# Weight sums of two MLPs on one core: adding transfers from GpSimd's queue in place of loads and VectorE additions

## The chip, the core and the metric

The kernel runs on one core of a Trainium2 chip. The metric is the device time of one execution in microseconds (us). The engines are called TensorE (PE; its weight loads are listed as PEld), VectorE (DVE), ScalarE (ACT), GpSimd (POOL) and SyncE (SP), which here issues the transfers.

## The reference

One inference step of a two-layer decoder, in fp32, for a prompt of 1024 tokens and a group of 8 x 8 sample tokens that share all weights. Layer 0 mixes an mLSTM and three dilated attentions, layer 1 is a sliding-window attention; the mixers are not touched here. Behind each mixer stands an MLP with a residual and a layer norm, and this is what the change works in:

```python
D_MODEL = 1024;  D_FF = 4 * D_MODEL
def sq_relu_mlp(x, w_up, w_down):
    return jnp.square(jax.nn.relu(x @ w_up)) @ w_down
...
xp = layer_norm(ALPHA * xp + sq_relu_mlp(xp, w_up[layer], w_down[layer]), ln2_g[layer], ln2_b[layer])
xs = layer_norm(ALPHA * xs + sq_relu_mlp(xs, w_up[layer], w_down[layer]), ln2_g[layer], ln2_b[layer])
```

## The kernel before

**Products and units.** Each matmul of the MLP is done by seven products of quadrants instead of eight (Strassen's scheme). The table `PRODUCTS` gives for each number which quadrants of the left and right operand are added or subtracted first, and into which quadrants of the result the product goes. On the way up the weights are the left operand, on the way down the right one; `product(q)` puts the weights' part into `w` as (first quadrant, second quadrant or None, sign). `UP_ORDER = (4, 2, 5, 3, 1, 7, 6)` and `DN_ORDER = (3, 4, 1, 5, 2, 7, 6)` are the orders in time. The hidden width is worked in two halves ("chunks"), each up and then down, and each product is cut into four units: 7 x 2 x 2 x 4 = 112 units `u` per MLP. Unit 0 of the first half has its twin in unit 56 of the second, unit 8 in unit 64, unit 11 in unit 67. The first MLP runs from about 1113 to 1790 us of the span, the second from 2212 to 2904 us.

**The weights' path.** For unit `u`, SP loads 128 x 1024 weights (512 KB) into one of five slots, `f_W_raw` (L2686), and, where the product has two weight quadrants, the second quadrant into one of three slots `f_b` (`load_second`, L2907). DVE adds or subtracts the two in place (`w_sum`, L3309). ACT rounds the sum to `f_W_hi` (`w_rounded`, L3123), DVE makes the rest `f_W_lo` (`w_rest`, L3298), and PE multiplies in three passes, high by high, low by high, high by low (`up_unit`, L3019; `down_unit`, L3048). The other operand goes the same way through four slots `f_R_raw`, `f_R_hi`, `f_R_lo` (sums at L3322 and L3330, casts at L3151, rests at L3343); on the way up in the second half its quadrants, and their second ones, come back from memory (`xT_f`). Five of the seven products have two weight quadrants each way: 5 x 4 x 2 x 2 = 80 units per MLP. Three of these five are plain additions (2, 5 and 1 on the way up, 1, 7 and 6 on the way down), two are differences.

**The order.** Every engine runs a list of steps `s`, and works for later units in it. SP loads unit `u = s + 4` in step `s`, once PE has finished unit `s - 1`; DVE's sum of unit `u` is in step `u - 3`, ACT's cast too, DVE's rest in step `u - 2`, PE's matmuls in step `u`. Each engine takes its instructions in the order written, so a wait holds everything behind it. ACT also has the copies and signs of finished products from PSUM (L3174), the relu, the square (L3185), the R casts and, at steps 8 and 16 of each half, two copies `f_hs` of the sample tokens' sums (L3201). PE's sample matmuls (L3000, L3001) of unit 8 wait for the first two of those copies, since they reuse the PSUM bank:

```python
if rel(u) == 8:
    pe.wait_ge(s_copied, 4 * pr.chunk + 2)
```

Behind the last product, DVE folds the sample rows (L3431) after everything else in its queue, and then the layer norm runs over nine tiles. POOL does two memsets in an MLP and nothing else.

**Semaphores.** A stage's semaphores are handed back when it is done, and cleared by SP at the start of a later stage that uses them. SP clears those that the first stages leave in the second attention, ahead of its loads there (L422).

Of the kernel before, what the change touches and what calls it, by code (L numbers as in the profile page):

```python
# [11 lines left out]
ALU = mybir.AluOpType  # L12
# [2578 lines left out]
UNITS = 4 * 7 * 2 * 2  # L2591
SPAN = UNITS // 2
QUADRANTS = ((2, 1), (1, 1), (2, 2), (1, 2))
W_SLOTS, R_SLOTS, B_SLOTS = 5, 4, 3
# [4 lines left out]
def product(q):  # L2599

    chunk, i = divmod(q, 14)
    number = UP_ORDER[i] if i < 7 else DN_ORDER[i - 7]
    a, b, dests = PRODUCTS[number]
    return Product(chunk, i < 7, number, *((a, b) if i < 7 else (b, a)), dests)
# [84 lines left out]
def mlp(nc, env, name, cfg, tiles):  # L2689
# [5 lines left out]
    def sem(nm):  # L2695
        return env["sems"].enter_context(nc.semaphore(f"{name}_{nm}"))
# [32 lines left out]
        return u % SPAN  # L2729

    def w_summed(u):
        return product(u // 4).w[1] is not None

    def r_summed(e):
        return product(ENTRIES[e].q).moving[1] is not None
# [29 lines left out]
    for q in range(UNITS // 4):  # L2765
        pr = product(q)
# [62 lines left out]

    w_loaded = cfg["w_loaded"]  # L2830
    b_loaded = [sem(f"b_loaded{i}") for i in range(B_SLOTS)]
    r_loaded = [sem(f"r_loaded{i}") for i in range(R_SLOTS)]
    w_high, w_low, r_high, r_low = (sem(x) for x in ("w_high", "w_low", "r_high", "r_low"))
    worked, halfway = sem("worked"), sem("halfway")
# [32 lines left out]
    def w_arrived(u):  # L2867
        s, before = w_loaded[u % W_SLOTS]
        return s, 16 * (before + u // W_SLOTS + 1)

    def r_count(e):
        return sum(16 for x in range(e + 1) if x % R_SLOTS == e % R_SLOTS and ENTRIES[x].load is not None)
# [27 lines left out]
    def emit(block):  # L2900
        @block.sync
        def _(sp):
            def load_second(key, src):
                b = B_AT[key]
                if b >= B_SLOTS:
                    sp.wait_ge(*summed.done(LENT[b - B_SLOTS]))
                sp.dma_start(second[b % B_SLOTS][:, :], src).then_inc(b_loaded[b % B_SLOTS], 16)  # L2907

            def stored_x(side, m):
                l, half = side  # L2910
                return x_store[half - 1, :, (4 * (l - 1) + 2 * m) * 512:(4 * (l - 1) + 2 * m + 2) * 512]

            if cfg["x_loaded"]:
                env["sems"].clear_spent(sp)
            for s in range(-4, UNITS):
                u = s + 4
                if u < UNITS:
                    pr = product(u // 4)
                    if s >= 1:
                        sp.wait_ge(worked, s)  # L2920
                    if u >= cfg["given"]:
                        load_w(sp, cfg, tiles, u)
                    if pr.w[1] is not None:
                        load_second(("w", u), w_block(cfg, pr.up, pr.chunk, pr.w[1], u % 4))
                if s == 0:
                    for half in range(2):
                        sp.wait_ge(t_out, (2, 5)[half])
                        sp.wait_ge(t_out2, (2, 4)[half])
                        sp.dma_start(x_store[half], xT_raw[half].rearrange("p k t -> p (k t)")).then_inc(x_stored, 16)
                    sp.dma_start(xs_store, hs[:, 4:12, :].rearrange("p k t -> p (k t)")).then_inc(x_stored, 16)  # L2930
                for e in LOADED.get(s, ()):
                    en = ENTRIES[e]
                    side, other, _ = product(en.q).moving
                    if e == 8:
                        sp.wait_ge(x_stored, 48)
                    if r_free(e):
                        sp.wait_ge(worked, r_free(e))
                    sp.dma_start(r_raw[e % R_SLOTS][:, :], stored_x(side, en.m)).then_inc(r_loaded[e % R_SLOTS], 16)
                    if other is not None:
                        load_second(("r", e), stored_x(other, en.m))  # L2940
                if s == 36:
                    sp.wait_ge(sop_low, 3)
                    sp.wait_ge(x_stored, 48)
                    sp.dma_start(hs[:, 4:12, :].rearrange("p k t -> p (k t)"), xs_store).then_inc(xs_loaded, 16)
                if s == UNITS - 6:
                    sp.wait_ge(*summed.done(("r", FIRST_ENTRY[LAST] - 1)))
                    sp.dma_start(gb, cfg["g"].to_broadcast([P, D])).then_inc(gb_loaded, 16)
                    sp.dma_start(bb, cfg["b"].to_broadcast([P, D])).then_inc(gb_loaded, 16)
            for i, m in enumerate(ORDER):
                sp.wait_ge(out_ready.sem, out_ready.done(i))  # L2950
                sp.dma_start(cfg["out"](m), acc[m][0:rows_of(m), :]).then_inc(stored[i // 5], 16)
                if i == 6:
                    sp.wait_ge(stored[0], 16 * 5)
                    cfg["prefetch"](sp)
            if cfg["ends"]:
                sp.wait_ge(stored[0], 16 * 5)
                sp.wait_ge(stored[1], 16 * 4)
# [151 lines left out]
        def _(act):  # L3109
# [8 lines left out]
            def w_rounded(u):  # L3118
                if w_summed(u):
                    act.wait_ge(*summed.done(("w", u)))  # L3120
                else:
                    act.wait_ge(*w_arrived(u))
                nc.scalar.copy(w_hi[u % W_SLOTS][:, :], w_raw[u % W_SLOTS][:, :]).then_inc(w_high, 1)  # L3123

            def r_source(e):
# [149 lines left out]
        @block.gpsimd  # L3275
        def _(pool):
            pool.memset(acc8[NS:2 * NS, :], 0.0).then_inc(cleared, 1)
            pool.wait_ge(cleared, 1)
            pool.memset(eps[:, :], EPS).then_inc(cleared, 1)

        @block.vector
        def _(dve):
# [228 lines left out]
def program(nc, a, o):  # L3511

    with ExitStack() as ctx:
# [3 lines left out]
        def sem(nm):  # L3517
            return ctx.enter_context(nc.semaphore(nm))
# [33 lines left out]
        w_in = a["w_in_ab"][0]  # L3552
        const_loaded = sem("const_loaded")
        copied = sem("copied")
        env = {"cst": cst, "const": a["const"], "sems": ctx, "const_loaded": const_loaded, "spent": None}
        w_sems = {}

# [28 lines left out]

        m_ranges = [(a, b - a) for a, b in m_parts]
        for g in range(NG):
            w_sems[f"g{g}"] = [sem(f"w_g{g}_{c}") for c in range(3)]
        w_sems["m"] = [sem(f"w_m{c}") for c in range(len(m_ranges))]  # L3590
        mlstm(nc, env, dict(
            x=a["xT"][0], raw=m_raw, low=m_low, xT_lo=m_xT_lo, parts=m_parts, w_sems=w_sems["m"], bias=a["b_gate_ab"][0:1, :], out=mix,
            C_p=o[2][0, 0], C_s=o[3][0], n_p=o[4][0, 0], n_s=o[5][0], m_p=o[6][0, 0], m_s=o[7][0],
# [38 lines left out]
            return dict(rate=rate, mask="m_pair" if rate == 16 else "m_dil", rope=a["rope"][g], out=og[g], kv_tiles=("last", "odd", "all")[g],  # L3632
                        kv_rows=kv_rows, spread=spread, store_sample=store_sample, copy_sample=copy_sample)

        wo_sem0 = sem("wo_loaded0")

        def prefetch_wo0(sp):
            sp.dma_start(w_group[:, :, :], a["w_out_ab"][0].rearrange("(k p) n -> p k n", p=P)).then_inc(wo_sem0, 16)
# [36 lines left out]
        def windowed():  # L3675
            out_p = o[14][0, 0].rearrange("s x h d -> s x (h d)")
            out_s = o[15][0].rearrange("b s x h d -> b s (x h d)")
            cache = a["cache_swa_kv"][0]
            def spread(sp, i, par):
                v = cache.rearrange("(b two) s x h d -> two b s (x h d)", two=2)  # L3680
                sp.dma_start(out_s.rearrange("(b two) s c -> two b s c", two=2)[par, i, 0:P - TD, :], v[par, i, TD:P, :])\
                    .then_inc(copied, 16)

            def store_sample(sp, qk, v, s):
                sp.dma_start(zs_c[:, 0:(HC + KVC) * DH], qk[0:NS, 0:(HC + KVC) * DH]).then_inc(s, 16)
                sp.dma_start(zs_c[:, (HC + KVC) * DH:(HC + 2 * KVC) * DH], v[0:NS, :]).then_inc(s, 16)

            def copy_sample(sp):

                sp.dma_start(out_s[:, P - TD:P, :], zs_c.rearrange("(b t) c -> b t c", t=TD)[:, :, HC * DH:(HC + 2 * KVC) * DH])\  # L3690
                    .then_inc(copied, 16)

            attention(nc, env, "c", [dict(
                rate=1, mask="m_swa", rope=a["rope"][0], out=mixT_c, kv_tiles="last",
                kv_rows=lambda i, par, which: [out_p[:, which, :]], spread=spread, store_sample=store_sample, copy_sample=copy_sample)],
                dict(heads=HC, qw=HC * DH, kw=KVC * DH, sinks=a["sinks_c"][0:1, :], x_tiles=None, x=x_mid[1][0:SEQ, :],
                     xs=x_mid[1][SEQ:SEQ + NS, :], w_sems=[w_sems["c"]], out_norm=True, x_given=[w_group[:, n, :] for n in range(2)],
                     chunks=[(2 * KVC * DH, [("qk", HC * DH, KVC * DH), ("v", 0, KVC * DH)]), (512, [("qk", 0, 512)]), (512, [("qk", 512, 512)])],
                     slots=c_slots, prefetch=None, follow=projection, x_stored=[(f_sems[0][0], 16 * 5), (f_sems[0][1], 16 * 4)],
                     load_chunk=lambda sp, g, c, dst: load_chunk(sp, dst, c, "c", c_ranges, a["w_in_c"][0])))  # L3700
# [6 lines left out]
                                          "h", "acc8", "hs", "hn", "sop", "small"))  # L3707
        key_stack = ExitStack()
        keys = key_stack.enter_context(nc.sbuf_tensor("sample_keys", [P, 9, WB], F32))
        x_loaded = [sem(f"x_loaded{i}") for i in range(3)]  # L3710

        def load_acc(sp, n):
            rows, dst = (P, w_group[:, n, :]) if n < NT else (NS, f0_tiles["acc8"][0:NS, :])
# [12 lines left out]
        def projection(psum, banks):  # L3726
# [4 lines left out]
                g=a["ln1_g"][1:2, :], b=a["ln1_b"][1:2, :], mlp_tiles=f1_tiles,  # L3731
                mlp=lambda: feed_forward(mlp, 1, f1_tiles, x_loaded=None, prefetch=lambda sp: None)), psum, banks)

        windowed()
        front.close()

# [56 lines left out]
```

## Time and profile before

| | |
|---|---|
| time, median of 3 runs | 2931.08 us (2930.93 to 2932.1) |
| profiled execution | 2933.86 us |
| its span in the trace | 2932.1 us |
| PE busy | 2734.4 us, 93% |
| DVE busy | 1958.9 us, 67% |
| ACT busy | 1212.5 us, 41% |
| POOL busy | 41.8 us, 1% |
| mean granted TensorE clock | 0.966 |

The span is the time from the first to the last recorded instruction; the profiled execution's time is 1.8 us more. A stage's limit is not read from these shares, which mix attention, projections and MLPs, but from the stretches, the waits and the single instructions in the section of rows below. "Granted clock" is the TensorE clock that the throttle gave, 1.00 being full speed.

### The profile page before, as it was taken

The numbers are of one execution on the slowest core, as the hardware profiler recorded it, in microseconds if no ns is written. First come the engines' busy times: TensorE is split into PE (matmuls) and PEld (weight loads), VectorE is DVE, ScalarE is ACT, GpSimd is POOL, SyncE is SP. The second block draws the span as 40 slices with busy tenths as digits, with TensorE's granted clock in tenths as the row PEclk, the third lists the DMA queues.
The fourth block names the chain that finished last, engine by engine and source line by source line (L and its number), as shares of the span: only waits on it lengthen the run. The fifth ranks groups of instructions, "written<-read, shape, count | busy, mean of one in ns | idle before, by whom it ended". The sixth has DMA issues, their size and how long they took to land. (4 is left out here: it accounts for less than half of the span.)

```text
span 2932.1 us, 40404 instructions
## 1 busy us (share of the span) xinstructions
PE 2734.4 (93%) x15671; PEld 2283.9 (78%) x15671; DVE 1958.9 (67%) x3297; ACT 1212.5 (41%) x2073; POOL 41.8 (1%) x52
## 2 busy tenths in 40 slices
PE   8998899999996979999999995999889999999996
PEld 7997788887884757888888884788777888888884
DVE  5556445445335766788859888676756778858788
ACT  4323234234223335453355435454535453354534
POOL 0000000000000110000000000000000000000000
PEclk9998899999997989999999997999999999999998
DMA  4004412435888964553557434121324553557433
GB/s 160 32 25 116 155 60 100 184 139 188 307 270 299 368 242 184 194 215 119 186 183 263 167 125 168 61 98 47 118 72 180 194 204 117 188 184 258 172 115 133
DMA packets 153420, 483.13 MB, mean 165 GB/s; under 512 B 21336, under 2 KB 36888, under 8 KB 149592
## 3 DMA queue, kind: packets, MB, share of 16 engines
q1 hardware_dynamic: 153240, 480.67, 46.9%
q8 instruction: 120, 1.97, 0.3%
q14 instruction: 60, 0.49, 0.1%
HBM read 434.19 MB, written 102.25 MB: 183 GB/s over the span
## 5 line engine op out<-in xcount | busy, mean ns | idle before, releaser
L3123 ACT CAST f_W_hi<-f_W_raw 128x1024 fp32r<-128x1024 f32 x224 | 235.2, 1052 | 470.9 <-DVE f_W_raw L3309 447.1
L3019 PE MATMUL f_ps<-f_R_hi,f_W_hi 128*128 128x512 f32 x896 | 353.5, 395 | 9.2 <-DVE f_R_lo L3343 9.2
L3019 PE MATMUL f_ps<-f_R_lo,f_W_hi 128*128 128x512 f32 x896 | 352.4, 393 | 0.0
L3019 PE MATMUL f_ps<-f_R_hi,f_W_lo 128*128 128x512 f32 x896 | 352.1, 393 | 0.0
L3048 PE MATMUL f_ps<-f_W_hi,f_R_hi 128*128 128x512 f32 x896 | 350.7, 391 | 1.1 <-DVE f_R_lo L3343 1.1
L3048 PE MATMUL f_ps<-f_W_lo,f_R_hi 128*128 128x512 f32 x896 | 350.6, 391 | 0.0
L3048 PE MATMUL f_ps<-f_W_hi,f_R_lo 128*128 128x512 f32 x896 | 349.5, 390 | 0.0
L3298 DVE TENSOR_TENSOR f_W_lo<-f_W_raw,f_W_hi 128x1024 fp32r<-128x1024 f32 x224 | 273.1, 1221 | 33.7 <-ACT f_W_hi L3123 33.7
L3355 DVE TENSOR_TENSOR f_h<-f_h,f_ps 128x1024 f32<-128x1024 f32 x128 | 153.3, 1218 | 155.7 <-PE f_ps L3001 107.3
L3019 PEld LDWEIGHTS f_ps<-f_R_hi,f_W_hi 128*128 128x128 f32 x896 | 169.5, 189 | 44.0 <-issue 9.6
L3048 PEld LDWEIGHTS f_ps<-f_W_hi,f_R_hi 128*128 128x128 f32 x896 | 168.1, 188 | 41.9 <-issue 1.9
L3019 PEld LDWEIGHTS f_ps<-f_R_hi,f_W_lo 128*128 128x128 f32 x896 | 169.5, 189 | 37.4
L3309 DVE TENSOR_TENSOR f_W_raw<-f_W_raw,f_b 128x1024 f32<-128x1024 f32 x160 | 195.1, 1219 | 5.1 <-DMA f_b<-in_w_up 5.1
L3048 PEld LDWEIGHTS f_ps<-f_W_hi,f_R_lo 128*128 128x128 f32 x896 | 168.2, 188 | 37.0
L3048 PEld LDWEIGHTS f_ps<-f_W_lo,f_R_hi 128*128 128x128 f32 x896 | 168.2, 188 | 36.3
L3019 PEld LDWEIGHTS f_ps<-f_R_lo,f_W_hi 128*128 128x128 f32 x896 | 169.6, 189 | 34.3
L3151 ACT CAST f_R_hi<-f_R_raw 128x1024 fp32r<-128x1024 f32 x128 | 134.7, 1052 | 139.1 <-DVE f_R_raw L3330 108.2
L3343 DVE TENSOR_TENSOR f_R_lo<-f_R_raw,f_R_hi 128x1024 fp32r<-128x1024 f32 x128 | 156.2, 1222 | 13.2 <-ACT f_R_hi L3151 12.4
L759 DVE COPY g_qk<-g_ps_b 128x512 f32<-128x512 f32 (+1 forms) x54 | 37.3, 690 | 172.1 <-PE g_ps_b L589 172.1
L1125 PE MATMUL m_ps_z<-m_w_hi,m_xT_hi 128*128 128x384 f32 (+2 forms) x360 | 128.4, 358 | 13.0 <-DVE m_w_lo L1444 12.9
L1125 PE MATMUL m_ps_z<-m_w_lo,m_xT_hi 128*128 128x384 f32 (+5 forms) x360 | 126.1, 352 | 0.0
L655 ACT COPY g_pT<-g_ps_a 128x512 f32<-128x512 f32 x35 | 20.3, 585 | 253.6 <-PE g_ps_a L534 253.6
(512 smaller groups left out, 5671.5 us busy)
## 6 DMA issues: line engine op xcount, KB each, us to landing
f_W_raw<-in_w_up SPq DMA_DIRECT2D x112, 512.0 KB, 3.6
f_W_raw<-in_w_down SPq DMA_DIRECT2D x112, 512.0 KB, 3.5
f_b<-in_w_up SPq DMA_DIRECT2D x80, 512.0 KB, 4.7
f_b<-in_w_down SPq DMA_DIRECT2D x80, 512.0 KB, 4.5
f_R_raw<-xT_f SPq DMA_DIRECT2D x40, 512.0 KB, 5.8
w_group<-in_w_in_ab SPq DMA_DIRECT2D x9, 2048.0 KB, 10.9
f_b<-xT_f SPq DMA_DIRECT2D x32, 512.0 KB, 6.0
out<-in_cache_dil_kv SPq DMA_DIRECT2D x8, 2016.0 KB
```

The lines of the kernel that those rows point to most:

```text
L655: nc.scalar.copy(dst, bank(*key)[:, 0:cols]).then_inc(banks.free(*key)[0], 1)
L759: last = dve.tensor_copy(dst[0:rows, a:a + w], bank(n, "z", c)[0:rows, at:at + w])
L1125: last = pe.matmul(zbank(par, c)[0:rows_out, 0:W_AT[c]], xp, wp, start=(k == 0 and q == 0), stop=(k == KT - 1 and q == len(passes) - 1))
L3019: last = pe.matmul(out[:, f * 512:(f + 1) * 512], wp[:, ws], xp[:, xs], start=(k == 0 and i == 0), stop=(k == 3 and i == 2))
L3048: last = pe.matmul(out, rp[:, ts], wp[:, ws], start=(starts and k == 0 and i == 0), stop=(stops and k == 1 and i == 2))
L3123: nc.scalar.copy(w_hi[u % W_SLOTS][:, :], w_raw[u % W_SLOTS][:, :]).then_inc(w_high, 1)
L3151: nc.scalar.copy(dst, r_source(e)).then_inc(r_high, 1)
L3298: dve.tensor_tensor(w_lo[i][:, :], w_raw[i][:, :], as32(w_hi[i][:, :]), ALU.subtract).then_inc(w_low, 1)
L3309: dve.tensor_tensor(w_raw[i][:, :], w_raw[i][:, :], other, op).then_inc(summed.sem, 1)
L3343: dve.tensor_tensor(low, src, high, ALU.subtract).then_inc(r_low, 1)
L3355: dve.tensor_tensor(hidden(u, dest), hidden(u, dest), pair_of(use)[:, :], op).then_inc(added.sem, 1)
```

## The change

In the three products of five whose weights are plain additions, the second quadrant is no longer loaded by SP and added by DVE. POOL issues a transfer from memory that adds to what lies in the slot (`accum_op=ALU.add`), after it has waited for SP's load of the first quadrant; ACT's cast waits for that transfer. The five new semaphores `w_added`, one for each slot, count the transfers. Differences stay on DVE. To have the semaphores, those of the first stages that are spent early (`early_sem`) are handed back before the second attention instead of later, and SP clears more of them there: 61 clearings in place of 38.

```diff
     def w_summed(u):
-        return product(u // 4).w[1] is not None
+        return product(u // 4).w[2] < 0
+
+    def w_grown(u):
+        return product(u // 4).w[2] > 0
...
+    w_added = [sem(f"w_added{i}") for i in range(W_SLOTS)]
...
+    def w_complete(u):
+
+        if w_grown(u):
+            return w_added[u % W_SLOTS], 16 * sum(w_grown(v) for v in range(u % W_SLOTS, u + 1, W_SLOTS))
+        return w_arrived(u)
...
-                    if pr.w[1] is not None:
+                    if w_summed(u):
                         load_second(("w", u), w_block(cfg, pr.up, pr.chunk, pr.w[1], u % 4))
...
                 if w_summed(u):
                     act.wait_ge(*summed.done(("w", u)))
                 else:
-                    act.wait_ge(*w_arrived(u))
+                    act.wait_ge(*w_complete(u))
...
             pool.memset(eps[:, :], EPS).then_inc(cleared, 1)
+            for u in range(UNITS):
+                pr = product(u // 4)
+                if w_grown(u):
+                    pool.wait_ge(*w_arrived(u))
+                    pool.dma_start(w_raw[u % W_SLOTS][:, :], w_block(cfg, pr.up, pr.chunk, pr.w[1], u % 4), accum_op=ALU.add)\
+                        .then_inc(w_added[u % W_SLOTS], 16)
...
+        early_sems, early_list = ExitStack(), []
+
+        def early_sem(nm):
+            early_list.append(early_sems.enter_context(nc.semaphore(nm)))
+            return early_list[-1]
...
-        w_sems["m"] = [sem(f"w_m{c}") for c in range(len(m_ranges))]
+        w_sems["m"] = [early_sem(f"w_m{c}") for c in range(len(m_ranges))]
...
+        env["spent"].given.extend(early_list)
+        env["spent"].stack.enter_context(early_sems)
         windowed()
```

(The same replacement of `sem` by `early_sem` is made for `w_sems` of the three groups, for `wo_loaded0` and for `x_loaded`.) With `w_summed` false for these products, their sums also leave the lists `SUMS` and `LENT`, from which DVE's order and the slots of `f_b` are counted.

DVE around steps 7 to 9 of the first MLP. The rows L3309 are the weight sums, L3355 adds a product to the hidden sum, L3298 and L3343 are the rests, L3322 the R sums; before:

```order
L3309 TENSOR_TENSOR f_W_raw<-f_W_raw,f_b 128x1024
L3355 TENSOR_TENSOR f_h<-f_h,f_ps 128x1024
L3343 TENSOR_TENSOR f_R_lo<-f_h,f_R_hi 128x1024
L3298 TENSOR_TENSOR f_W_lo<-f_W_raw,f_W_hi 128x1024
L3309 TENSOR_TENSOR f_W_raw<-f_W_raw,f_b 128x1024
L3355 TENSOR_TENSOR f_h<-f_h,f_ps 128x1024
L3298 TENSOR_TENSOR f_W_lo<-f_W_raw,f_W_hi 128x1024
L3309 TENSOR_TENSOR f_W_raw<-f_W_raw,f_b 128x1024
L3322 TENSOR_TENSOR f_R_raw<-f_h 128x1024 x2
```

The same place after, all lines being 16 further down:

```order
L3371 TENSOR_TENSOR f_h<-f_h,f_ps 128x1024
L3359 TENSOR_TENSOR f_R_lo<-f_h,f_R_hi 128x1024
L3314 TENSOR_TENSOR f_W_lo<-f_W_raw,f_W_hi 128x1024
L3371 TENSOR_TENSOR f_h<-f_h,f_ps 128x1024
L3314 TENSOR_TENSOR f_W_lo<-f_W_raw,f_W_hi 128x1024
L3338 TENSOR_TENSOR f_R_raw<-f_h 128x1024 x2
```

The three sums, of units 9 to 11, are gone, and the rest keeps its order: the R sums stand right behind a weight rest.

DVE at the end of an MLP, the last product's units and the fold of the sample rows (L3431); before:

```order
L3377 TENSOR_TENSOR w_group<-w_group,f_ps 128x2x512 x2
L3298 TENSOR_TENSOR f_W_lo<-f_W_raw,f_W_hi 128x1024
L3343 TENSOR_TENSOR f_R_lo<-f_R_raw,f_R_hi 128x1024
L3309 TENSOR_TENSOR f_W_raw<-f_W_raw,f_b 128x1024
L3330 TENSOR_TENSOR f_R_raw<-f_h 128x1024
L3298 TENSOR_TENSOR f_W_lo<-f_W_raw,f_W_hi 128x1024
L3343 TENSOR_TENSOR f_R_lo<-f_R_raw,f_R_hi 128x1024
L3431 COPY f_h<-f_acc 64x1024
```

The same place after:

```order
L3393 TENSOR_TENSOR w_group<-w_group,f_ps 128x2x512 x2
L3314 TENSOR_TENSOR f_W_lo<-f_W_raw,f_W_hi 128x1024
L3359 TENSOR_TENSOR f_R_lo<-f_R_raw,f_R_hi 128x1024
L3346 TENSOR_TENSOR f_R_raw<-f_h 128x1024
L3314 TENSOR_TENSOR f_W_lo<-f_W_raw,f_W_hi 128x1024
L3359 TENSOR_TENSOR f_R_lo<-f_R_raw,f_R_hi 128x1024
L3447 COPY f_h<-f_acc 64x1024
```

The sum of the last unit is gone; the rests before the fold stay.

POOL in the first MLP, after (before, only the two memsets stood there):

```order
L3287 MEMSET f_acc 64x1024
L3289 MEMSET f_eps 128x1
L3294 DMA f_W_raw<-in_w_up 128x1024 x12
L3294 DMA f_W_raw<-in_w_down 128x1024 x12
L3294 DMA f_W_raw<-in_w_up 128x1024 x12
L3294 DMA f_W_raw<-in_w_down 128x1024 x12
```

Twelve transfers stand for the three products of each half and direction, 48 in an MLP.

## Rows read from the trace of the kernel before

**Rows 1.** Windows: MLP 1, MLP 2, one stretch. Columns in the text below.

```profile
1113.00:1790.00 677.00, 671.18 (x3079) 555.79 (x3080) 528.05 (x469) 310.20 (x324) 0.00 (x0) 0.99 0.51 178
2212.00:2904.00 692.00, 686.78 (x3104) 560.87 (x3104) 534.11 (x483) 314.77 (x333) 0.00 (x0) 1.00 0.50 175
1200.00:1280.00 80.00, 80.00 (x374) 66.91 (x373) 70.86 (x63) 42.29 (x47) 0.00 (x0) 1.00 0.73 261
```

The columns are start:end and length in us, then busy us (and instructions) of PE, PEld, DVE, ACT and POOL, the granted clock, the mean busy share of the DMA engines, and GB/s. The third stretch is one in which R operands are loaded too.

**Rows 2.** PE's waits, whole span: total us, times, longest us.

```profile
PE f_ps L3000 <- ACT f_hs L3201: 8.9, 4, 3.5
PE f_ps L3048 <- DVE f_R_lo L3343: 1.1, 2, 0.9
```

**Rows 3.** Timeline of ACT, unit 8: start, us, [idle before, releaser].

```profile
1167.72 1.03 ACT L3174 ACTIVATE f_h<-f_ps 128x1024 f32<-128x1024 f32 x1
...
1169.94 1.05 ACT L3123 CAST f_W_hi<-f_W_raw 128x1024 fp32r<-128x1024 f32 x1 [1.19 <-DVE f_W_raw L3309]
...
1174.18 1.05 ACT L3201 COPY f_hs<-f_ps 128x512 f32<-128x512 f32 x2
```

**Rows 4.** Timeline of PE, unit 8's sample matmul after its wait.

```profile
1175.28 0.38 PE L3000 MATMUL f_ps<-f_W_hi,f_sop 128*128 128x256 f32 x1 [3.45 <-ACT f_hs L3201]
```

**Rows 5.** DVE's weight sums: line, shape, count, busy us, mean ns, idle before.

```profile
L3309 DVE TENSOR_TENSOR f_W_raw<-f_W_raw,f_b 128x1024 f32<-128x1024 f32 x160 | 195.1, 1219 | 5.1 <-DMA f_b<-in_w_up 5.1
```

**Rows 6.** Transfers: count, KB each, median us from issue to landing.

```profile
f_W_raw<-in_w_up SPq DMA_DIRECT2D x112, 512.0 KB, 3.6
...
f_b<-in_w_up SPq DMA_DIRECT2D x80, 512.0 KB, 4.7
...
f_b<-xT_f SPq DMA_DIRECT2D x32, 512.0 KB, 6.0
...
sp_kT<-in_keysT SPq DMA_DIRECT2D x8, 1024.0 KB, 9.9
```

**Rows 7.** Timeline of SP, the loads of units 11 and 12.

```profile
1160.02 0.33 SPq L2686 DMA_DIRECT2D f_W_raw<-in_w_up  x1
...
1166.41 0.33 SPq L2686 DMA_DIRECT2D f_W_raw<-in_w_up  x1
```

**Rows 8.** Timeline of DVE, the sum of unit 11 and the R sums.

```profile
1168.69 1.22 DVE L3309 TENSOR_TENSOR f_W_raw<-f_W_raw,f_b 128x1024 f32<-128x1024 f32 x1
1169.83 2.35 DVE L3322 TENSOR_TENSOR f_R_raw<-f_h 128x1024 f32<-128x1024 f32 x2
```

**Rows 9.** Timeline, second half: load and cast of unit 67, PE's unit 64.

```profile
1501.78 0.33 SPq L2686 DMA_DIRECT2D f_W_raw<-in_w_up  x1
...
1511.70 1.05 ACT L3123 CAST f_W_hi<-f_W_raw 128x1024 fp32r<-128x1024 f32 x1 [1.20 <-DVE f_W_raw L3309]
...
1514.72 0.39 PE L3000 MATMUL f_ps<-f_W_hi,f_sop 128*128 128x256 f32 x1 [1.13 <-ACT f_hs L3201]
```

**Rows 10.** Timeline, end of the second MLP: units 110 and 111, the fold.

```profile
2870.41 0.33 SPq L2686 DMA_DIRECT2D f_W_raw<-in_w_down  x1
...
2875.89 0.33 SPq L2686 DMA_DIRECT2D f_W_raw<-in_w_down  x1
...
2885.04 1.22 DVE L3309 TENSOR_TENSOR f_W_raw<-f_W_raw,f_b 128x1024 f32<-128x1024 f32 x1
...
2886.30 1.05 ACT L3123 CAST f_W_hi<-f_W_raw 128x1024 fp32r<-128x1024 f32 x1 [4.56 <-DVE f_W_raw L3309]
...
2889.83 0.69 DVE L3431 COPY f_h<-f_acc 64x1024 f32<-64x1024 f32 x1
```

**Rows 11.** Timeline, second attention: SP's load of x, PE's first transpose.

```profile
1835.16 0.35 SPq L422 DMA_DIRECT2D w_group<-x_mid  x1
...
1871.76 1.03 PE L534 MATMUL c_ps_c<-consts,w_group 128*128 128x128 f32 x8
```

**Rows 12.** Windows right after PE's waits in units 8 and 64; columns as [rows 1].

```profile
1175.00:1179.00 4.00, 3.72 (x13) 3.32 (x14) 1.82 (x2) 1.70 (x3) 0.00 (x0) 0.57 0.20 53
...
1514.00:1516.00 2.00, 1.28 (x10) 1.24 (x11) 0.05 (x1) 1.63 (x3) 0.00 (x0) 1.00 0.03 8
```

## What the change should do to the time

> **What bounds the kernel now.** I read the busy time by stretch first. The change touches only the two MLPs, and there TensorE (PE) is busy 671 of 677 us in the first and 687 of 692 us in the second, at the full clock but for short dips, with VectorE (DVE) at 528 and 534 us [rows 1]. So work taken from DVE is worth only what PE waits for DVE, or for somebody whom DVE holds up. The list of PE's waits says how much that is: 8.9 us in four waits of the sample products for ScalarE's copies `f_hs`, and 1.1 us in two waits for `f_R_lo` [rows 2]. The rest of the MLPs is PE back to back. One place is not PE's: behind the last product of each MLP, the layer norm starts when DVE has got through its queue (fold, L3431), and 30 us of norms, stores and, in the second MLP, the end of the program follow from there.
>
> The four waits are one place seen four times: unit 8 of each half of each MLP (units 8 and 64, two of some 3.4 us and two of 1.1). In the first, ScalarE (ACT) does one PSUM copy until 1167.72 + 1.03 = 1168.75, then sits until DVE's weight sum for unit 11 is there, casts it at 1169.94, casts two R operands behind DVE's R sums, squares, and reaches the two `f_hs` copies at 1174.18 [rows 3]; PE, ready at 1175.28 - 3.45 = 1171.83, starts at 1175.28 [rows 4]. Unit 11 belongs to product 5, a plain addition: its sum is one of those that go.
>
> **What goes.** Of 160 DVE sums of 1.219 us [rows 5] 96 go (three of five: products 2, 5 and 1 on the way up, 1, 7 and 6 on the way down, 4 units each, twice, in two MLPs): 117 us of DVE time. PE covers nearly all of it, so I price it at the places above and at nothing elsewhere. SP loses 96 issues of the second operand; they stand behind the load of their own unit, so that load isn't earlier. Bytes from memory are the same.
>
> **What comes.** The sum of unit u is ready when its load has landed, GpSimd (POOL) has woken and issued, and the accumulating transfer has landed. Call that last part A, from the load's landing to the sum's. ACT's cast of u waits for it; behind it in ACT's queue stand the R casts, squares and `f_hs` copies. POOL has nothing else queued. No row of this trace shows an accumulating transfer or one from POOL's queue, so A is bounded by other rows. Below: a plain load of the same 512 KB lands 3.6 us after issue, so A is at least 3.6. Above: 1024 KB lands in at most 9.9 us [rows 6]. Between: the transfer reads two streams of 512 KB. The second operand, issued 0.4 us behind the first load, lands 4.7 us after its own issue, so a second 512 KB adds 4.7 + 0.4 - 3.6 = 1.5 us and A would be 3.6 + 1.5 = 5.1 before anything for POOL's waking and issuing, and before meeting other traffic, which lifted the R operands' second loads to 6.0 us [rows 6]. I take A = 6.0, the row of the same size in company, and keep 3.6 to 9.9.
>
> The Trainium skill (DMA: Bandwidth & Descriptors, "Anatomy of one DMA") fits a transfer from GpSimd's queue as 2.0 us plus bytes over 436 GB/s. For one stream of 512 KB that is an estimate of 3.2 us, for two 4.4, which would put this change in the first rival below. No run here shows it yet, and the plain load of this trace, at 3.6, is already over the one-stream figure.
>
> **The four waits.** Unit 11's load is issued at 1160.02 [rows 7] and lands at 1163.62; the sum lands at 1163.62 + A. Before, the cast started at 1169.94, so the break-even is A = 6.3. The gain cannot pass 1.14 us, the step from the sum's start to the R sum's in DVE's queue (1168.69 to 1169.83) [rows 8], reached at 1168.75, A = 5.1. Unit 67 is alike: load at 1501.78, cast at 1511.70 after 1.20 idle, PE's wait 1.13 [rows 9]; break-even 1511.70 - 1501.78 - 3.6 = 6.3, full gain at 5.1. With A = 6.0: four times 0.3 = 1.2 us gained.
>
> **The two tails.** The last weight block, unit 111, is loaded at 2875.89; DVE sums it at 2885.04, ACT casts it at 2886.30, the R cast and `f_R_lo` follow, then the fold at 2889.83 [rows 10]. After: 2875.89 + 3.6 + 6.0 = 2885.5, so ACT's cast, and all behind it, is 0.8 us earlier. The bound is the removed pass, 1.14; break-even A = 6.8. Everything behind is a chain of norms on DVE, so it shifts whole; the first MLP's tail is built alike. Two times 0.8 = 1.6 us. The 1.1 us of PE's waits for `f_R_lo` lies inside and is not counted again.
>
> **Side edits.** Five more semaphores and the ones made "early" are cleared by SP in the second attention, 23 clearings more than 38. SP's next work is its load of x at 1835.16, and PE first transposes that tile at 1871.76 [rows 11]: 36 us cover 23 clearings, so I price them at nothing. No row prices one; without that cover they would stand on the path once.
>
> **Sum.** In us, for A over 5.7: 4 x (A - 6.3) + 2 x (A - 6.8); at 6.0, -1.2 - 1.6 = -2.8. The profiled execution took 2933.86 with a span of 2932.1, so 2929.3 of span; off the median of the runs, 2931.08, it is 2928.3. A measurement of this kernel can tell about 0.2% from no change, 5.9 us: the sum is inside it for A from 5.5 to 7.4.
>
> **Rivals.**
> - *The sum lands before ACT asks* (A up to 5.1). Then 4 x 1.14 + 2 x 1.14 = 6.8 us go. The clock may add to it: after the wait of 3.45 us PE ran at a granted clock of 0.57 for 4 us, which is the lower level for most of that stretch, and after the wait of 1.13 at 1.00 [rows 12]; four us at 0.57 of full speed lose 4 x 0.43 = 1.7 us. Whether a wait of 2.3 us still brings it, these rows don't say: 0 to 3.4 us more. 2921 to 2924. For it: the engines are idle between loads at half their time, share 0.51 [rows 1]. Against: 5.1 leaves nothing for POOL.
> - *Slower: the accumulated block takes the place of DVE's sum as what ACT waits for, and comes later.* It decides from A = 6.5. At 9.9: 4 x 3.6 = 14.4, tails 2 x 3.1 = 6.2, and the waits of units 64, now 4.7 us, dip the clock too, 2 x 1.7 = 3.4: 24 us, 2955. At 8: 9 to 13 us, 2940 to 2944. For it: two transfers now stand in a row where they ran side by side, the next unit's load is issued 6.4 us after the last [rows 7] and meets the accumulation, and beside the R loads the share is 0.73 already [rows 1]. 
> - *Slower: the engines run out.* In the last eight units of each MLP every block is accumulated. A unit takes 5.5 us there, the step between SP's loads at 2870.41 and 2875.89 [rows 10]; a load fills 1.5 of it. From 4 us of occupation per accumulation the queue grows; at 8 us by 4 us a unit, 32 us in eight, less some 10 of lead: 22 a layer, 2975. At the two-stream price of 3.0 us it can't happen.
> - That the change doesn't do what it says is out: the order of instructions has 96 transfers on POOL and 64 sums left on DVE.
>
> **How the numbers follow.** Forecast (A 5.5 to 7.4, 2928.3, its own range 2925 to 2937): 0.43. On time: 0.26. Late: 0.26. Engines run out: 0.05. Faster by over 0.2% 0.26, within 0.2% 0.43, slower 0.31. The range 2920 to 2955 takes in A from 3.6 to 9.9 with the clock's bonus and leaves out some 0.15.
>
> **What would show it.** Right: about 64 rows of the sum on DVE, its busy time in each MLP down by some 58 us, and PE's busy time the same. A is read from the transfer's issue-to-landing row for POOL's queue, about 6 us less POOL's waking. ACT's cast of unit 11 should start within half a us of before, and PE's waits for `f_hs` total 7 to 9 us. If these fall to 4 us, A was near 5; if they pass 11 us, the second rival holds. The fold should come 0.5 to 1.1 us earlier against the last load. Wrong would be a PE wait at a place not named here, for `f_W_lo` above all, or longer DVE passes beside POOL's work.

## The result and the profile after

| | before | changed |
|---|---|---|
| time, median of 4 runs | 2931.01 us (2930.92 to 2932.1) | 2957.18 us (2952.35 to 2962.15) |
| profiled execution, span | 2932.1 us | 2956.0 us (2957.78 us of time) |

The ratio is 1.0088, with an interval of 1.0076 to 1.01: the change makes the kernel 26 us slower. The forecast was 2928.3 with a range up to 2955. All times of several runs are medians; of the ten runs of experiment 6 one took 4608.9 us at a granted clock of 0.55 and does not enter its ratio.

Where the 23.9 us between the two spans lie is read from the first and last matmul of each MLP on the two traces. The first MLP began at 1113.39 before and 1117.41 now (+4.0), took 682.2 us before and 687.9 now (+5.7); from its last matmul to the first of the second MLP it took 417.0 and 416.1 (-0.9); the second MLP took 691.1 and 706.2 (+15.1). All these are counted from start to start. Behind the start of the last matmul both kernels have 28.4 us. The 4.0 us ahead of the first MLP lie before any adding transfer; the first experiment deals with them.

The busy times of the changed kernel, from the page, and its two MLPs in windows (columns as in [rows 1]):

```profile
PE 2739.4 (93%) x15671; PEld 2286.9 (77%) x15671; DVE 1851.1 (63%) x3201; ACT 1207.0 (41%) x2073; POOL 125.0 (4%) x148
...
1117.00:1794.00 677.00, 667.14 (x3054) 552.12 (x3055) 472.45 (x415) 301.49 (x316) 40.63 (x47) 0.99 0.63 179
2221.00:2913.00 692.00, 676.89 (x3044) 552.82 (x3044) 469.45 (x413) 301.59 (x315) 40.68 (x47) 0.99 0.61 174
```

DVE lost what it was to lose, 528 to 472 us in the first MLP [rows 1], and in the same 677 us PE has 4 us less of work done. The DMA engines are busier, 0.63 against 0.51, for the same GB/s. The groups that answer to [rows 2, 5, 6]: PE's waits, DVE's sums, GpSimd's issues and the transfers.

```profile
PE f_ps L3010 <- ACT f_hs L3211: 19.4, 4, 7.3
...
PE f_ps L3058 <- DVE f_R_lo L3359: 3.3, 4, 1.4
...
PE f_ps L3048 <- ACT f_hn L3211: 2.4, 1, 2.4
```

```profile
L3325 DVE TENSOR_TENSOR f_W_raw<-f_W_raw,f_b 128x1024 f32<-128x1024 f32 x64 | 78.0, 1218 | 0.0
...
L3294 POOL DMA_DIRECT2D f_W_raw<-in_w_up x48 | 41.6, 867 | 473.3 <-DMA f_W_raw<-in_w_up 473.3
```

```profile
f_W_raw<-in_w_up SPq DMA_DIRECT2D x112, 512.0 KB, 4.6
f_W_raw<-in_w_down SPq DMA_DIRECT2D x112, 512.0 KB, 3.6
f_W_raw<-in_w_up POOLq DMA_DIRECT2D x48, 512.0 KB, 6.9
f_W_raw<-in_w_down POOLq DMA_DIRECT2D x48, 512.0 KB, 6.0
```

The waits for `f_hs` are the same four as before, grown from 8.9 to 19.4 us, and a fifth has come, 2.4 us for `f_hn` behind unit 17. The adding transfers land 6.9 and 6.0 us (medians) after GpSimd starts to issue them, which includes its 0.87 us; and the plain loads of the way up, untouched by the diff, now take 4.6 us where they took 3.6 [rows 6].

How that looks at the worst place, unit 64 of the second MLP. This timeline shows SP, POOL, ACT and PE around the sum of unit 67 (start, us, [idle before, releaser]):

```profile
2619.22 0.86 POOL L3294 DMA_DIRECT2D f_W_raw<-in_w_up  x1 [6.12 <-DMA f_W_raw<-in_w_up]
...
2619.79 0.33 SPq L2686 DMA_DIRECT2D f_W_raw<-in_w_up  x1
...
2626.75 0.86 POOL L3294 DMA_DIRECT2D f_W_raw<-in_w_up  x1 [6.67 <-DMA f_W_raw<-in_w_up]
...
2636.10 1.04 ACT L3133 CAST f_W_hi<-f_W_raw 128x1024 fp32r<-128x1024 f32 x1 [5.91 <-DMA f_W_raw<-in_w_up]
...
2638.01 1.05 ACT L3211 COPY f_hs<-f_ps 128x512 f32<-128x512 f32 x2
...
2639.12 0.58 PE L3010 MATMUL f_ps<-f_W_hi,f_sop 128*128 128x256 f32 x1 [7.32 <-ACT f_hs L3211]
```

The first row is the adding transfer of unit 66. The load of unit 67 is issued 0.6 us behind it, and GpSimd wakes on its landing 7.0 us later instead of 3.6. The adding transfer of unit 67 then meets SP's loads of a weight block and two R operands, issued at 2626.34 to 2627.18, and its sum is there 9.35 us after GpSimd woke. From load to cast it takes 16.3 us, where the same way took 10.1 in the kernel before:

```profile
2606.21 0.33 SPq L2686 DMA_DIRECT2D f_W_raw<-in_w_up  x1
...
2616.29 1.05 ACT L3123 CAST f_W_hi<-f_W_raw 128x1024 fp32r<-128x1024 f32 x1 [0.91 <-DVE f_W_raw L3309]
...
2619.31 0.38 PE L3000 MATMUL f_ps<-f_W_hi,f_sop 128*128 128x256 f32 x1 [1.09 <-ACT f_hs L3201]
```

In the changed kernel PE waits 7.32 us for a copy that stands behind that cast, and then runs slowly, as it did before in unit 8 [rows 12]:

```profile
2639.00:2643.00 4.00, 3.88 (x13) 3.50 (x14) 1.77 (x2) 1.49 (x3) 0.00 (x0) 0.50 0.16 39
```

The granted clock is 0.50 for these 4 us, the lower of its two levels, after a wait of 7.32 us; before, with a wait of 1.09 us there, this place ran at full speed (0.38 us for its first sample matmul, against 0.58 now).

### The profile page after: what moved, and what is told of

Same layout as the page of the kernel before. It is cut to its first block and busy times, and to the rows that moved or that the text cites. A ratio compares the mean times of both kernels' runs of the same rounds, so it can differ in the third digit from the quotient of the medians.

```text
span 2956.0 us, 40235 instructions
## 1 busy us (share of the span) xinstructions
PE 2739.4 (93%) x15671; PEld 2286.9 (77%) x15671; DVE 1851.1 (63%) x3201; ACT 1207.0 (41%) x2073; POOL 125.0 (4%) x148
## 3 DMA queue, kind: packets, MB, share of 16 engines
q0 software_dynamic: 13824, 50.34, 10.1%
## 5 line engine op out<-in xcount | busy, mean ns | idle before, releaser
L1125 PE MATMUL m_ps_z<-m_w_hi,m_xT_hi 128*128 128x384 f32 (+2 forms) x360 | 128.3, 358 | 13.4 <-DVE m_w_lo L1444 13.4
L3010 PE MATMUL f_ps<-f_W_hi,f_sop 128*128 128x256 f32 (+1 forms) x360 | 108.1, 321 | 19.4 <-ACT f_hs L3211 19.4
```

The costliest lines, as they stand in the source:

```text
L1125: last = pe.matmul(zbank(par, c)[0:rows_out, 0:W_AT[c]], xp, wp, start=(k == 0 and q == 0), stop=(k == KT - 1 and q == len(passes) - 1))
L3010: pe.matmul(out, both, w_hi[w][:, cols], start=first, stop=False)
```

## The experiments

**1. The side edits alone.** The semaphores stay as in the changed kernel; every second quadrant is loaded by SP and summed by DVE.

```diff
-        return product(u // 4).w[2] < 0
+        return product(u // 4).w[1] is not None and not w_grown(u)
...
-        return product(u // 4).w[2] > 0
+        return product(u // 4).w[2] > 0 and False
```

> The change's side edits alone: the new and the early semaphores and their clearing stay, the second quadrants go back to SP's loads and VectorE's sums. Theory (the late sums cost all of it): 2931, within 6 us of before, PE's waits for f_hs 8.9 us in total. Rival (the side edits cost part: the first MLP began 4.0 us later in the changed kernel's profile, before any adding transfer): 2935, with the first up matmul of the first MLP at about 1117 instead of 1113.

Measured: 2936.02 us against 2934.5 for the kernel before on the same chip, ratio 1.0006 (0.9997 to 1.0016): no difference. The first up matmul of the first MLP begins at 1112.69, and PE's wait for the copies is as before:

```profile
PE f_ps L3010 <- ACT f_hs L3211: 9.0, 4, 3.5
```

So the 4.0 us ahead of the first MLP are not the price of the side edits, and the rival falls. Other traces of kernels with the same side edits say so too: experiments 2, 3 and 9 begin the first MLP at 1111.97, 1110.03 and 1111.72, the changed kernel once more (experiment 10) at 1115.58. What makes this start vary is not known. On this chip the kernel before itself runs from 2929 to 2940 us; each comparison below is with runs of the kernel before on the chip of that experiment.

**2. Product 5 back on DVE.**

```diff
-        return product(u // 4).w[2] > 0
+        return product(u // 4).w[2] > 0 and not (product(u // 4).up and product(u // 4).number == 5)
```

(As in experiment 1, and in all the following kernels with fewer adding transfers, `w_summed` takes the others.)

> The changed kernel, but the sums of product 5 on the way up (units 8 to 11 and 64 to 67) are VectorE's again. Theory (what is paid is the late sum in front of the f_hs copies): the steps of the profile at units 8, 9, 10, 64 and 65, 0.5 + 0.5 + 3.6 + 8.4 = 13 us, go, so 2944, with PE's waits for f_hs back near 9 us in total; the wait behind unit 17 and the later tails stay. Rival (transfers run out everywhere, so the loss only moves): over 2952.

Measured: 2945.47 us, 1.0034 (1.002 to 1.0047). PE's waits:

```profile
PE f_ps L3010 <- ACT f_hs L3211: 8.9, 4, 3.5
...
PE f_ps L3048 <- ACT f_hn L3211: 5.5, 2, 3.0
PE f_ps L3058 <- DVE f_R_lo L3359: 5.1, 4, 2.6
```

The four waits are back at 8.9 us, and with 16 of 96 transfers gone half of the loss is: 1.0034 against 1.0068 for the changed kernel (experiment 10). What stays is the wait behind unit 17, here in both MLPs, and the tails, as expected. The rival, a loss that only moves to other waits, doesn't hold: those of `f_hn` and `f_R_lo` grew from 5.7 us in the changed kernel's trace to 10.6, and half of the loss is gone all the same.

**3. The changed kernel with the copies ahead of the cast.** ACT's loop runs `sample_steps(s)` before `w_rounded(s + 3)` in steps 8 and 16 of each half.

```diff
+                if s > 0 and s % SPAN in (8, 16):
+                    sample_steps(s)
                 if s + 3 < UNITS and s != -2:
                     w_rounded(s + 3)
...
-                if s > 0:
+                if s > 0 and s % SPAN not in (8, 16):
                     sample_steps(s)
```

> The changed kernel with one move on ScalarE: in steps 8 and 16 of each half the two f_hs copies stand before the weight cast instead of behind it. Theory (the sum's lateness reaches PE only through ScalarE's order): the waits for f_hs and f_hn (21.8 us) shrink below 4 and the clock dips with them, 2957 - 18 to 25 = 2932 to 2939, and no new wait for f_W_lo above 2 us. Rival (the transfers fall behind PE's pace): the waits turn up as PE waiting for f_W_lo, 2950 or more.

Measured: 2931.26 us, 0.9993 (0.998 to 1.0005): against the kernel before all of the loss is gone by one move on ACT, with every adding transfer in place.

```profile
PE f_ps L3058 <- DVE f_R_lo L3361: 4.8, 4, 2.7
PE f_ps L3010 <- ACT f_hs L3211: 2.7, 3, 1.1
```

No wait for `f_W_lo` has come in. The transfers keep PE's pace; it was the order on ACT that carried most of a late sum to PE. What they still cost, the next experiment shows.

**4. The same move in the kernel before.**

> The kernel before with the same move of the f_hs copies. Theory: the 8.9 us of PE's waits for f_hs go and with them one or two clock dips of 1.7 us, 2931 - 9 to 12 = 2919 to 2922. Rival (PE then waits for the weight cast that now stands behind the copies, or for the next thing): 2927 or more.

Measured: 2921.95 us, 0.9955 (0.9938 to 0.9971). No wait for `f_hs` is left. ACT in unit 8 of the first MLP: the copies, then the cast of unit 11, which starts 1.3 us behind them:

```profile
1170.69 1.07 ACT L3201 COPY f_hs<-f_ps 128x512 f32<-128x512 f32 x2
1171.99 1.05 ACT L3123 CAST f_W_hi<-f_W_raw 128x1024 fp32r<-128x1024 f32 x1 [0.23 <-DVE f_W_raw L3311]
```

This version beats both kernels. It also shows that the third is not a success of the adding transfers: with the same move, they cost 9 us (2931.3 against 2922.0). The waits for `f_R_lo`, 1.1 us here and 4.8 there, and for `f_hs`, none here and 2.7 there, are the larger part of it.

**5. A plain load from GpSimd's queue.** POOL's transfer goes into `f_b` without adding, and DVE adds (the edits that give DVE back these sums and the waits for them are left out below).

```diff
...
-                    pool.dma_start(w_raw[u % W_SLOTS][:, :], w_block(cfg, pr.up, pr.chunk, pr.w[1], u % 4), accum_op=ALU.add)\
+                    b = B_AT["w", u]
+                    if b >= B_SLOTS:
+                        pool.wait_ge(*summed.done(LENT[b - B_SLOTS]))
+                    pool.dma_start(second[b % B_SLOTS][:, :], w_block(cfg, pr.up, pr.chunk, pr.w[1], u % 4))\
...
```

> The changed kernel, but GpSimd's transfer is a plain load of the second quadrant into f_b, issued at the same place (after the wait for the first quadrant), and VectorE adds again. It parts the price of adding from that of GpSimd's queue. Theory (adding makes the transfer long: GpSimd's queue held the engines 3.1 us per transfer where a plain load held them 1.4): the plain transfer lands 4 to 5 us after its issue instead of 6.9 and 6.0. Rival (the queue itself is slow): still 6 us or more. The time of this kernel, with the sum on VectorE behind the transfer, is between 2935 and 2955.

Measured: 2941.85 us, 1.0031 (1.0021 to 1.0041). The transfers of POOL's queue, and what that queue took of the engines' time here and in the changed kernel (packets, MB, share of 16 engines):

```profile
f_b<-in_w_up POOLq DMA_DIRECT2D x48, 512.0 KB, 3.8
f_b<-in_w_down POOLq DMA_DIRECT2D x48, 512.0 KB, 3.9
...
q0 software_dynamic: 13824, 50.34, 5.4%
```

```profile
q0 software_dynamic: 13824, 50.34, 10.1%
```

From the same queue a plain load lands in 3.8 to 3.9 us, near the 3.6 of SP's [rows 6]; an adding one takes 5.4 to 5.5 where only every second unit has one (experiment 9) and 6.0 to 6.9 in the changed kernel. So it is the adding that makes it long, and its company that makes it longer. Per transfer the engines are held 0.054 x 2940.0 / 96 = 1.65 us by the plain form and 0.101 x 2956.0 / 96 = 3.1 us by the adding one. The rival falls. The kernel still loses 8 us: its waits for `f_hs` are the 8.9 us of before, but those for `f_R_lo` are 7.3 us where they were 1.1.

**6. Copies ahead, last product on DVE.** As experiment 3, with `w_grown` only for `u < UNITS - 4`.

> The f_hs copies ahead of the cast, and the last product of each MLP summed by VectorE as before; the other sums by adding transfers. Theory (what is left of the loss with the copies moved, 2931.3 against 2922.0, is the late sum in front of the last fold): PE's waits for f_R_lo fall from 4.8 to near 1.1 us, 2924 to 2927. Rival (it is transfers in each other's way all along): 2930 or more.

Measured: 2928.03 us, 0.9976 (0.9966 to 0.9986), in place of 2931.26; PE's waits for `f_R_lo`:

```profile
PE f_ps L3058 <- DVE f_R_lo L3361: 1.6, 2, 1.4
```

The wait for `f_R_lo` goes, as expected, and 3 us with it. The time is 1 us above the range given, 6 above experiment 4. Its trace has waits that experiment 4 lacks, all at units whose sums or whose neighbours' sums are transfers: 3.3 us at units 19 and 20 and 0.9 at unit 52. The profile names no releaser for two of them ("issue"):

```profile
PE f_ps L3029 <- issue: 2.6, 2, 1.5
...
PE f_ps L3058 <- DVE w_group L3395: 0.9, 1, 0.9
```

Whether the rest of the 6 us is the transfers' or the spread of the runs isn't shown.

**7. Copies ahead, adding only where no copy and no fold follows.** As experiment 3, with products 2 (up), 1 and 7 (down) alone.

> The f_hs copies ahead of the cast, and adding transfers only for products 2 (up), 1 and 7 (down), which stand in front of no f_hs copy and no fold. Theory (a late sum is free where units of lead cover it, and VectorE's time saved there is worth nothing, since PE covers it): 2922 within 3 us, as with the copies moved alone. Rival (the adding transfers slow all others): 2928 or more. Rival (VectorE's time is worth something): under 2918.

Measured: 2922.77 us, 0.9961 (0.9947 to 0.9975), as experiment 4. 48 sums (58 us) taken off DVE gain nothing, and 48 adding transfers cost nothing where units of lead cover them. Both rivals fall.

**8. The traffic without the wait.** The transfers add into a spare tile, each behind the landing of the last, and ACT casts the first quadrant at once; the second quadrants of the plain additions are missing in the result. The spare tile is the third slot of `f_b`, so DVE's sums have two.

```diff
-                    act.wait_ge(*w_complete(u))
+                    act.wait_ge(*w_arrived(u))
...
-                    pool.dma_start(w_raw[u % W_SLOTS][:, :], w_block(cfg, pr.up, pr.chunk, pr.w[1], u % 4), accum_op=ALU.add)\
+                    pool.dma_start(sink[:, :], w_block(cfg, pr.up, pr.chunk, pr.w[1], u % 4), accum_op=ALU.add)\
...
```

> The changed kernel with the adding transfers aimed at a spare tile, one after the other, and ScalarE casting the first quadrant as soon as that is loaded; the second quadrants of the plain additions are thereby left out of the result. The traffic and GpSimd's work stay, the wait for the sum is gone, and VectorE's sums too. Theory (the price is the wait alone): 2922 to 2930, with PE's waits for f_hs at 8.9 - 4.6 = 4 to 5 us. Rival (the traffic is the price): 2945 or more.

Measured: 2926.06 us, 0.998 (0.9971 to 0.999).

```profile
PE f_ps L3010 <- ACT f_hs L3211: 4.5, 2, 2.3
```

```profile
f_b<-in_w_up POOLq DMA_DIRECT2D x48, 512.0 KB, 6.5
f_b<-in_w_down POOLq DMA_DIRECT2D x48, 512.0 KB, 5.7
```

The transfers are nearly as long as in the changed kernel (6.9 and 6.0), and the loss is gone: the price is ACT's wait for them. Whether the traffic has a small price of its own isn't shown, since no run has this kernel without it. With neither wait nor DVE sum in front, the copies' waits halve, as the forecast's 1.14 us a place said.

**9. Every second unit.** `w_grown` only for odd units, so that unit 11, 67, 19 and 111 keep their adding transfer and the unit ahead of each has none; ACT's order is as in the changed kernel.

```diff
-        return product(u // 4).w[2] > 0
+        return product(u // 4).w[2] > 0 and u % 2 == 1
```

> The changed kernel with adding transfers only for every second unit (the odd ones, units 11, 67, 19 and the last one, 111, among them); the units between are VectorE's again. Theory (the sums are late above all because the first quadrant's load is issued within 1.1 us of the adding transfer of the unit before and lands 5 to 7 us after its issue instead of 3.6): the loads land in 3.6 to 4.5 us again, and unit 67 of the second MLP needs 10 to 12 us from load issue to cast instead of 16.3, PE's waits for f_hs total 9 to 12 us, 2935 to 2942. Rival (the adding transfer by itself is too long): waits for f_hs of 15 us or more, 2946 or more.

Measured: 2933.39 us, 0.9999 (0.9989 to 1.0008), a little faster than expected. Unit 67 of the second MLP, the same rows as above:

```profile
2602.76 0.33 SPq L2686 DMA_DIRECT2D f_W_raw<-in_w_up  x1
...
2606.69 0.86 POOL L3294 DMA_DIRECT2D f_W_raw<-in_w_up  x1 [11.96 <-DMA f_W_raw<-in_w_up]
...
2612.24 1.06 ACT L3133 CAST f_W_hi<-f_W_raw 128x1024 fp32r<-128x1024 f32 x1 [0.32 <-DMA f_W_raw<-in_w_up]
...
2615.26 0.38 PE L3010 MATMUL f_ps<-f_W_hi,f_sop 128*128 128x256 f32 x1 [0.51 <-ACT f_hs L3211]
```

Load to landing 3.9 us, landing to cast 5.55, together 9.5 where it was 16.3; PE waits 0.51 us instead of 7.32. Over the kernel:

```profile
PE f_ps L3010 <- ACT f_hs L3211: 5.7, 4, 2.5
PE f_ps L3058 <- DVE f_R_lo L3359: 3.0, 2, 1.9
```

An adding transfer with none ahead of it is early enough: the four waits are shorter than the 8.9 us of before. What made them long at these places was the transfer of the unit ahead; the transfer itself, which the rival held too long, is still there. The waits for `f_R_lo` in the tails give 1.9 us of it back (1.1 before, 3.0 here), and the rest is within what the comparison can tell.

**10. The changed kernel once more.**

> The changed kernel as it is, on the same chip as the run beside it, for a second sample. Theory: 1.006 to 1.010 of the kernel before, 2950 to 2962.

Measured: 2955.05 us, 1.0068 (1.0052 to 1.0085): the loss is there on this chip too, 21 us.

```profile
PE f_ps L3010 <- ACT f_hs L3211: 19.7, 4, 6.8
...
PE f_ps L3058 <- DVE f_R_lo L3359: 8.0, 4, 2.7
```

The four waits are as in the first trace, but the rest lies elsewhere. There is no wait for `f_hn`: the sum of unit 19 in the first MLP, 16.6 us from load to cast there, takes 10.3 here. The last products, which cost 0.7 and 1.9 us there, cost 5.3 and 5.2. So which units meet in the queues differs from one execution to the next.

## Why the prediction was wrong

**The bound of the kernel and the places** held. PE sets the time, 58 us of DVE time off its path are worth nothing (experiment 7), and three quarters of what the MLPs lost lies at the places that the prediction named: in PE's first matmuls of the units around them, units 8 to 10 and 64 to 66 shift by 1.0 us in the first MLP and 12.0 in the second, the last product's by 0.7 and 1.9, of 20.8 in all. The rest is 4.0 us behind unit 17 and 1.2 at the first unit of the second MLP, whose first matmul took 0.77 us instead of 0.47; nothing here shows that the latter is the change. In the trace of experiment 10 these places have 23 of 25 us, 12.5 at the four waits and 10.5 at the last products.

**The step that failed** is the sum of "The four waits": "lands at 1163.62; the sum lands at 1163.62 + A". It kept the load's landing at 3.6 us, a row of the kernel before, and let only A be unknown. Load to landing (read at GpSimd's issue, 0.3 us behind the landing itself), from there to the cast, and both, in us; "before" is load to cast in the kernel before:

| | load | A | both | before | PE's wait, before and after |
|---|---|---|---|---|---|
| forecast | 3.6 | 6.0 | 9.6 | 9.9 | |
| first MLP, unit 11 | 5.4 | 5.7 | 11.1 | 9.9 | 3.45, 4.18 |
| first MLP, unit 67 | 4.4 | 6.0 | 10.4 | 9.9 | 1.13, 1.60 |
| second MLP, unit 11 | 6.1 | 7.3 | 13.4 | 9.9 | 3.27, 6.28 |
| second MLP, unit 67 | 7.0 | 9.35 | 16.3 | 10.1 | 1.09, 7.32 |
| first MLP, unit 111 | 5.1 | 5.4 | 10.5 | 10.8 | |
| second MLP, unit 111 | 5.9 | 6.5 | 12.4 | 10.4 | |
| first MLP, unit 19 (not in the forecast) | 7.0 | 9.6 | 16.6 | 11.05 | none, 2.41 |

The rows of unit 67 in the first MLP and of unit 19:

```profile
1510.29 0.33 SPq L2686 DMA_DIRECT2D f_W_raw<-in_w_up  x1
...
1514.73 0.86 POOL L3294 DMA_DIRECT2D f_W_raw<-in_w_up  x1 [3.76 <-DMA f_W_raw<-in_w_up]
...
1520.70 1.03 ACT L3133 CAST f_W_hi<-f_W_raw 128x1024 fp32r<-128x1024 f32 x1
```

```profile
1221.81 0.33 SPq L2686 DMA_DIRECT2D f_W_raw<-in_w_up  x1
...
1228.83 0.87 POOL L3294 DMA_DIRECT2D f_W_raw<-in_w_up  x1 [6.75 <-DMA f_W_raw<-in_w_up]
...
1238.45 1.05 ACT L3133 CAST f_W_hi<-f_W_raw 128x1024 fp32r<-128x1024 f32 x1 [7.08 <-DMA f_W_raw<-in_w_up]
...
1241.46 1.12 PE L3048 MATMUL f_ps<-consts,f_hs 128*128 128x128 f32 x4 [2.41 <-ACT f_hn L3211]
```

Where "both" is at 10.4, PE lost 0.5 us; where it is at 16.3, 6.2. The break-even of 9.9 and the way the lateness passes to PE were right: the four places are 11.4 us later in all, and PE's waits grew by 10.5. A = 6.0 is near what a transfer with the way free takes (experiment 9: 5.55). But at the six places of the forecast the load took 5.65 us on average and A 6.7, in the trace of experiment 10 6.8 and 6.7: a fixed 3.6 was the larger miss. In the five rows of units 11, 67 and 19 the load is issued 0.2 to 1.1 us behind the adding transfer of the unit before it, and the next weight and R loads meet the transfer itself. The prediction had this as an argument for its second rival ("the next unit's load is issued 6.4 us after the last and meets the accumulation") and had no term for it in the sum. The Trainium skill (DMA: Bandwidth & Descriptors, "Issuing engines are not separate DMA queues") says that transfers issued by different engines run on the same 16 DMA engines and interleave; the load that took 3.9 us with the way free and 7.0 behind an adding transfer agrees.

**Unit 17** wasn't in the list, though the prediction held that only its six places would feel a late sum. Its `f_hs` and `f_hn` copies stand behind the cast of unit 19 in the same manner, but before they came early enough to leave no wait, so the list of waits that the prediction started from did not show them. With the sum at 16.6 us they became the fifth wait; in the trace of experiment 10, with 10.3 us, they did not. A list of waits shows what is late now, not what is next.

**The tails** were forecast 0.8 us earlier each, and came later. The end of the second MLP, answering to [rows 10]:

```profile
2897.90 0.33 SPq L2686 DMA_DIRECT2D f_W_raw<-in_w_down  x1
...
2903.77 0.86 POOL L3294 DMA_DIRECT2D f_W_raw<-in_w_down  x1 [2.75 <-DMA f_W_raw<-in_w_down]
...
2910.30 1.05 ACT L3133 CAST f_W_hi<-f_W_raw 128x1024 fp32r<-128x1024 f32 x1 [2.35 <-DMA f_W_raw<-in_w_down]
...
2913.78 0.69 DVE L3447 COPY f_h<-f_acc 64x1024 f32<-64x1024 f32 x1
```

Load to cast is 12.4 us where it was 10.4, and load to fold 15.9 where it was 13.9: 2.0 us later, by the same cause. In the first MLP the cast of unit 111 came in time, 10.5 us behind its load where it was 10.8, and the fold yet later, 15.0 where it was 14.3: DVE had waited 1.44 us for the cast of unit 110. That path the prediction left out: DVE's rests of the last units stand in one queue ahead of the fold, so the cast of each of them counts, not of unit 111 alone. In the trace of experiment 10, at the end of the second MLP, DVE waited 6.94 us for the cast of unit 109, which came 16.7 us behind its load. What follows the fold shifts whole, as forecast, but it is 42.2 us to the end of the program, in both kernels, and not 30.

**The rivals.** The second, with a sum that comes later than DVE's did, is what happened. Its place, its order of size and its clock dips were right; at A = 9.9 it gave 2955, at the edge of the range, and that price was for a fixed A at all places. The third, engines that run out in the last eight units, didn't happen: the transfers hold the engines 3.1 us each, under the 4 us from which it was to decide, and even the 5.3 us of a last product in experiment 10, where the transfers of units 109 and 110 took 9.0 to 10.8 us to land, are far from its 22. Its cousin did, for short stretches: in the stretch of the first MLP with R loads the engines' share is 0.84 now, against 0.71 in the same 40 us of the kernel before (a window around unit 19; the last three columns are clock, share and GB/s), and the longest way in the table, unit 19's, lies there:

```profile
1213.00:1253.00 40.00, 37.59 (x176) 31.52 (x175) 30.45 (x28) 19.18 (x21) 2.60 (x3) 0.96 0.84 249
```

The first, a gain, is what experiment 9 has at units 11 and 67 alone: the waits for `f_hs` fall by 3.2 us there, of the 4.6 that this rival held possible.

**Side edits** cost nothing that could be measured, as forecast (experiment 1).

## What to carry to other kernels

Moving an addition from an engine that is not the bound to a transfer saved nothing here, and made the operand's way longer by a second landing in a row. Before such a move, count the whole way, from the first issue to the consumer, with the loads it now overlaps, and compare it with the lead that the buffers give. When a producer becomes later, look at everything that stands behind its consumer in the same queue, also where no wait shows yet. Here the cheapest cure was on the consumer: two small copies ahead of the cast that waits are worth 12.5 us in the kernel before (experiment 4), without any change of transfers.

## What the runs showed of the hardware

An adding transfer of 512 KB in fp32 held the DMA engines 3.1 us where a plain one from the same queue held them 1.65, and landed 6.0 to 6.9 us after issue instead of 3.8 to 3.9 (experiment 5); with none in the unit ahead it landed in 5.4 to 5.5 (experiment 9). The Trainium skill (DMA: Bandwidth & Descriptors, "Anatomy of one DMA") gives a fit of 2.0 us plus bytes over 436 GB/s: an estimate of 3.2 us for 512 KB, below the 3.8 and 3.9 measured in company, and of 4.4 for two streams, well below the 6.0 and 6.9.

GpSimd spends 0.87 us on each such issue, 83 us in all, and 0.53 on a plain one (experiment 5). This time lies on the way to the sum, but nothing else stood behind it in GpSimd's queue. It was 0.86 to 1.01 us in all 96 issues, so the late sums were not late there.

PE's granted clock stood at 0.50 for the 4 us after the wait of 7.32 us, and at full speed where that wait is 1.09. The prediction left open what a wait between 1.1 and 3.5 us brings, and the runs answer both ways: behind 2.41 us at unit 17 the granted clock was 0.62 for the next 4 us, behind 2.98 us at the same place in experiment 2 it was 1.00; behind 2.32 and 2.14 us at unit 8 in experiment 8 it was 1.00 and 0.60.
